# An RWKV-7 / pooling step on one core: output projection weights split by output tile

## The diff under test

A unit is split by output tile: part 0 holds the 128 columns of the even tile, part 1 those of the odd one, each over all eight input blocks. A part is split when the tile before with the same half of the buffer is done. Tile A2 moves ahead of YU, A3 ahead of the mean, and the variance behind A4. VectorE's bias and gate of the second token half, and ScalarE's high parts of it, move up to the samples' read-out and the tiles A0 and A1.

```diff
 def pe_out_unit(pe, name):
     wait_free(pe, j)
     ...
+    pe.wait_ge(whi_half, 2 * g + m % 2 + 1)
+    pe.wait_ge(wlo_half, 2 * g + m % 2 + 1)
     for k in range(KT):
-        if m % 2 == 0 and k in (0, 4):
-            pe.wait_ge(whi_half, 2 * g + k // 4 + 1)
-            pe.wait_ge(wlo_half, 2 * g + k // 4 + 1)
...
 # order on TensorE
-GY A0 tG A1 U YU smean A2 A3 svar SS0 A4 A5 SS1 SS2 A6 A7 SS3 TO0 B0 ...
+GY A0 tG A1 U A2 YU A3 smean SS0 A4 svar A5 SS1 SS2 A6 A7 SS3 TO0 B0 ...
...
+def act_wo_part(eng, n, e):
+    u, cols = U_WO + n, slice(e * P, (e + 1) * P)
+    eng.wait_ge(raw_loaded[u % 2], 16 * ((u + 1) // 2))
+    wait_filled(eng, js("AB"[(n - 1) // 4] + str(2 * ((n - 1) % 4) + e)) if n else J_STO)
+    act(WHI[0][:, :, cols], RAW[u % 2][:, :, cols], ACT.Copy).then_inc(whi_half, 1)
...
+def dve_wo_part(eng, n, e):
+    ...
+    eng.wait_ge(whi_half, 2 * n + e + 1)
+    tt(WLO[0][:, :, cols], RAW[u % 2][:, :, cols], WHI[0][:, :, cols].bitcast(F32), SUB).then_inc(wlo_half, 1)
...
 # ScalarE, after the read-out's copy
-tG out, split 1, U out, masked_uv 0, squares, masked_uv 1, split 2, root,
-masked_uv 2, high(1, 0..7), split 3, masked_uv 3, samples' high, split 4, ...
+high(1, 0..3), part 1.0, tG out, high(1, 4..7), part 1.1, U out, masked_uv 0, part 2.0,
+masked_uv 1, part 2.1, squares, masked_uv 2, part 3.0, root, part 3.1, masked_uv 3,
+samples' high, part 4.0, part 4.1, ...
 # VectorE, after the low parts of the first half
-GY out, out A0 A1, split 1, YU out, mean, decayed 0, biased(1), out A2 A3, split 2, summed 0,
-gated(1), scale, low(1, 0..3), decayed 1, low(1, 4..7), out A4 A5, split 3, decayed 2, summed 1,
-decayed 3, summed 2, samples' low, out A6 A7, split 4, ...
+biased(1), GY out, gated(1, 0..3), out A0, gated(1, 4..7), part 1.0, low(1, 0..3), out A1, decayed 0,
+part 1.1, low(1, 4..7), out A2, YU out, decayed 1, part 2.0, out A3, mean, part 2.1, decayed 2,
+summed 0, out A4, decayed 3, part 3.0, scale, out A5, part 3.1, summed 1, summed 2, samples' low,
+out A6, part 4.0, out A7, part 4.1, ...
```

More of the change, by code:

```diff
@@ L64 @@
 SMP_JOBS = ("s0t0", "s0t1", "s0t2", "s0t3", "Q", "M", "tV", "tBK", "bonus", "P2", "XT2", "gate0", "gate1", "gate2", "gate3",
-            "gate4", "gate5", "gate6", "gate7", "YT", "GY", "A0", "tG", "A1", "U", "YU", "smean", "A2", "A3", "svar", "SS0",
-            "A4", "A5", "SS1", "SS2", "A6", "A7", "SS3", "TO0", "B0", "B1", "TO1", "TO2", "B2", "B3", "TO3", "B4", "B5",
+            "gate4", "gate5", "gate6", "gate7", "YT", "GY", "A0", "tG", "A1", "U", "A2", "YU", "A3", "smean", "SS0", "A4",
+            "svar", "A5", "SS1", "SS2", "A6", "A7", "SS3", "TO0", "B0", "B1", "TO1", "TO2", "B2", "B3", "TO3", "B4", "B5",
             "norm1", "B6", "B7")
@@ L1014, in pe_samples @@
             mm.then_inc(filled, 2)
+            pe_out_unit(pe, "A2")
             j = js("YU")
@@ L1041, in out_rows @@
                                        S0T[q][:, g].rearrange("p b v -> p (b v)")) for g in range(KT)])
+            pe_out_unit(pe, "A3")
             sample_mean()
-            pe_out_unit(pe, "A2")
-            pe_out_unit(pe, "A3")
-            sample_var()
             sums(0)
             pe_out_unit(pe, "A4")
+            sample_var()
             pe_out_unit(pe, "A5")
@@ L1284, in act_half_split @@
             u = U_F0 + f
-            b = u % 2 if f >= 0 else 0
+            b = u % 2
             wait_split(eng, u)
@@ L1288, in act_half_split @@
                 act(WHI[b][:, 4 * e:4 * e + 4], RAW[u % 2][:, 4 * e:4 * e + 4], ACT.Copy).then_inc(whi_half, 1)
-        def act_wo_split(eng, n):
-            act_half_split(eng, n - WO_U)
+        def act_wo_part(eng, n, e):
[3 more added lines that the diff above has]
+            act(WHI[0][:, :, cols], RAW[u % 2][:, :, cols], ACT.Copy).then_inc(whi_half, 1)
         def act_copy_out(eng, j, dst, src, func=ACT.Copy, scale=1.0):
@@ L1476, in high @@
                 act(GHI[:, k, 256 * h:256 * h + 256], R[:, k, 256 * h:256 * h + 256], ACT.Copy).then_inc(gn_hi, 1)
-            act_wo_split(eng, 0)
+            act_wo_part(eng, 0, 0)
+            act_wo_part(eng, 0, 1)
             for k in range(KT):
@@ L1483, in act_samples @@
             act(SM["GT"][:], bank(j, 1)[:, 0:KT * NS].rearrange("p (a b) -> p a b", a=KT), ACT.Copy).then_inc(emptied[j % 4], 1)
[L1484 to L1488, removed]
             def masked_uv(q):
@@ L1501, in out_rows @@
                 act_copy_out(eng, js(f"TO{q}"), rows2(SO[q][:]), both(js(f"TO{q}")))
+            for k in range(4):
+                high(1, k)
+            act_wo_part(eng, 1, 0)
+            act_copy_out(eng, js("tG"), rows2(SM["G"][:]), both(js("tG"))[0:NS])
+            for k in range(4, KT):
+                high(1, k)
+            act_wo_part(eng, 1, 1)
+            j = js("U")
+            act_copy_out(eng, j, SM["UV"][0:NS].rearrange("s (g p v) -> s p g v", g=KT, p=2),
+                         both(j)[0:NS].rearrange("s p (g v) -> s p g v", g=KT))
             masked_uv(0)
+            act_wo_part(eng, 2, 0)
+            masked_uv(1)
+            act_wo_part(eng, 2, 1)
             wait_emptied(eng, js("smean"))
             act(GQS[:], R[:, :, SEQ:T], ACT.Square).then_inc(gn_smp, 1)
-            masked_uv(1)
-            act_wo_split(eng, 2)
+            masked_uv(2)
+            act_wo_part(eng, 3, 0)
             j = js("svar")
@@ L1510, in act_samples @@
             act(GRS[:], s8(j), ACT.Sqrt, bias=CC["eps"][:, 1:2], scale=1.0 / HD).then_inc(emptied[j % 4], 2)
[L1511 to L1514, removed]
+            act_wo_part(eng, 3, 1)
             masked_uv(3)
@@ L1517, in act_samples @@
             act(GHI[:, :, SEQ:T], R[:, :, SEQ:T], ACT.Copy).then_inc(gn_hi, 1)
-            act_wo_split(eng, 4)
+            act_wo_part(eng, 4, 0)
+            act_wo_part(eng, 4, 1)
             out_rows(0)
@@ L1523, in act_samples @@
                 act_gained(eng, k)
-            act_wo_split(eng, 5)
+            act_wo_part(eng, 5, 0)
+            for k in range(4, 6):
+                act_gained(eng, k)
+            act_wo_part(eng, 5, 1)
             out_rows(1)
             out_rows(2)
-            for k in range(4, KT):
+            for k in range(6, KT):
                 act_gained(eng, k)
-            act_wo_split(eng, 6)
+            act_wo_part(eng, 6, 0)
+            act_wo_part(eng, 6, 1)
             out_rows(3)
-            act_wo_split(eng, 7)
+            act_wo_part(eng, 7, 0)
+            act_wo_part(eng, 7, 1)
             j = js("norm1")
@@ L1750, in dve_half_split @@
                 tt(WLO[b][:, ks], RAW[u % 2][:, ks], WHI[b][:, ks].bitcast(F32), SUB).then_inc(wlo_half, 1)
-        def dve_wo_split(eng, n):
-            dve_half_split(eng, n - WO_U)
+        def dve_wo_part(eng, n, e):
+            u, cols = U_WO + n, slice(e * P, (e + 1) * P)
+            eng.wait_ge(raw_loaded[u % 2], 16 * ((u + 1) // 2))
+            eng.wait_ge(whi_half, 2 * n + e + 1)
+            tt(WLO[0][:, :, cols], RAW[u % 2][:, :, cols], WHI[0][:, :, cols].bitcast(F32), SUB).then_inc(wlo_half, 1)
         def dve_wo_out(eng, *names):
@@ L2167, in dve_samples @@
                 gated(0, k)
-            dve_wo_split(eng, 0)
+            dve_wo_part(eng, 0, 0)
+            dve_wo_part(eng, 0, 1)
             for k in range(KT):
                 low(0, k)
+            for k in range(KT):
+                biased(1, k)
             need("DC")
@@ L2189, in summed @@
                     tt(st, st, bank(j, h), ADD).then_inc(emptied[j % 4], 1)
-            dve_wo_out(eng, "A0", "A1")
-            dve_wo_split(eng, 1)
+            for k in range(4):
+                gated(1, k)
+            dve_wo_out(eng, "A0")
+            for k in range(4, KT):
+                gated(1, k)
+            dve_wo_part(eng, 1, 0)
+            for k in range(4):
+                low(1, k)
+            dve_wo_out(eng, "A1")
+            decayed(0)
+            dve_wo_part(eng, 1, 1)
+            for k in range(4, KT):
+                low(1, k)
+            dve_wo_out(eng, "A2")
             wait_filled(eng, js("YU"))
@@ L2195, in dve_samples @@
             tt(R[:, :, tok], R[:, :, tok], s8(js("YU")), ADD).then_inc(emptied[js("YU") % 4], 2)
+            decayed(1)
+            dve_wo_part(eng, 2, 0)
+            dve_wo_out(eng, "A3")
             sample_mean()
[L2197 to L2201, removed]
+            dve_wo_part(eng, 2, 1)
+            decayed(2)
             summed(0)
-            for k in range(KT):
-                gated(1, k)
+            dve_wo_out(eng, "A4")
+            decayed(3)
+            dve_wo_part(eng, 3, 0)
             sample_scale()
[L2206 to L2213, removed]
+            dve_wo_out(eng, "A5")
+            dve_wo_part(eng, 3, 1)
             summed(1)
-            decayed(3)
             summed(2)
@@ L2218, in dve_samples @@
             tt(GLO[:, :, SEQ:T], R[:, :, SEQ:T], GHI[:, :, SEQ:T].bitcast(F32), SUB).then_inc(gn_lo, 1)
-            dve_wo_out(eng, "A6", "A7")
```

(23 more changed lines are left out.)

## What the kernel has to compute

```python
S, y = wkv7_scan(wkv_prev, r_h, decay, k_h, v_h, -kk, kk * a_h)   # the samples start from a state
mu = jnp.mean(y, axis=-1, keepdims=True)
var = jnp.mean(jnp.square(y - mu), axis=-1, keepdims=True)
y = ((y - mu) * lax.rsqrt(var + GN_EPS)).reshape(B, T, D) * gn_w + gn_b
y = y + bonus.reshape(B, T, D)
out = (y * g) @ w_o                                               # 1024 x 1024
...
x = x + out
x = x + jnp.square(jax.nn.relu(rmsnorm(x) @ ffn_w1)) @ ffn_w2
```

## Baseline

| | before |
|---|---|
| time, median of 3 runs | 1404.22 us |
| the profiled execution's own span | 1400.3 us |
| TensorE busy | 1352.9 us (97%) |
| VectorE busy | 898.2 us (64%) |
| ScalarE busy | 659.3 us (47%) |
| output projection's matmuls (L647), first start to last | 505.7 to 588.4 us |
| chain that ended last: L647's share | 3.9% |
| chain that ended last: FFN's matmuls (L1096) | 55% |

### Profiler output for the unedited kernel

One profiled execution on the slowest core, in us unless ns is written; L12 is line 12 of the kernel. 1 busy time (PEld: TensorE's weight loads), 2 busy tenths in 40 slices (PEclk: granted clock), 3 DMA queues, 4 the chain that ended last, 5 costly groups with the idle time before them and its releaser, 6 DMA issues.

```text
span 1400.3 us, 33514 instructions
## 1 busy us (share of the span) xinstructions
PE 1352.9 (97%) x14880; PEld 1315.6 (94%) x14880; DVE 898.2 (64%) x1170; ACT 659.3 (47%) x893; POOL 29.3 (2%) x28
## 2 busy tenths in 40 slices
PE   6999998999999898999999999999999999999998
PEld 4899998988989898999999999999999999999997
DVE  6855258696976658576556667756677767555553
ACT  3533236464655545464444544434544545543443
POOL 0000002020110000000000000000000000000000
PEclk8999999999999989999999999999999999999999
DMA  4323200000041213675555544454555555546551
GB/s 129 109 92 111 76 1 4 3 3 3 3 56 37 69 62 95 187 232 188 186 181 181 172 161 151 157 167 159 168 184 165 177 169 178 168 160 185 167 165 64
DMA packets 178704, 172.41 MB, mean 123 GB/s; under 512 B 22656, under 2 KB 176584, under 8 KB 178562
## 3 DMA queue, kind: packets, MB, share of 16 engines
q1 hardware_dynamic: 178562, 170.28, 38.6%
HBM read 165.09 MB, written 5.18 MB: 122 GB/s over the span
## 4 chain that ended last, share of the span: by engine, by line
PE 91%; DVE 4%; ACT 2%; issue 1%; DMA 0%; ACTq 0%; SPq 0%; DVEq 0%
PE ps L1096 55%; PE ps L601 11%; PE ps L682 7%; PE ps L647 4%; PE ps L630 2%; PE ps L849 1%; PE ps L1121 1%; PE ps L858 1%; PE ps L695 1%; PE ps L801 1%; PE ps L997 1%; DVE wkv_P1T L2006 1%; PE ps L923 1%; PE ps L763 1%; PE ps L717 1%
## 5 line engine op out<-in xcount | busy, mean ns | idle before, releaser
L1288 ACT ACTIVATE w_hi<-w_raw 128x1024 fp32r<-128x1024 f32 x272 | 273.3, 1053 | 450.1 <-PE ps L1096 417.0
L1750 DVE TENSOR_TENSOR w_lo<-w_raw,w_hi 128x1024 fp32r<-128x1024 f32 x272 | 321.1, 1222 | 60.5 <-ACT w_hi L1288 60.2
L1096 PE MATMUL ps<-hidden_hi,w_hi 128*128 128x256 f32 (+1 forms) x1024 | 297.7, 291 | 0.1
L1096 PE MATMUL ps<-xs_hi,w_hi 128*128 128x256 f32 (+1 forms) x1024 | 296.4, 289 | 0.0
L1096 PE MATMUL ps<-hidden_lo,w_hi 128*128 128x256 f32 (+1 forms) x1024 | 295.8, 289 | 0.0
L1096 PE MATMUL ps<-xs_lo,w_hi 128*128 128x256 f32 (+1 forms) x1024 | 295.6, 289 | 0.0
L1096 PE MATMUL ps<-hidden_hi,w_lo 128*128 128x256 f32 (+1 forms) x1024 | 294.3, 287 | 0.0
L1096 PE MATMUL ps<-xs_hi,w_lo 128*128 128x256 f32 (+1 forms) x1024 | 294.2, 287 | 0.0
L1096 PEld LDWEIGHTS ps<-hidden_hi,w_hi 128*128 128x128 f32 x1024 | 193.0, 188 | 2.1 <-DVE hidden_lo L2431 1.8
L1096 PEld LDWEIGHTS ps<-hidden_lo,w_hi 128*128 128x128 f32 x1024 | 192.9, 188 | 0.3
L1096 PEld LDWEIGHTS ps<-xs_hi,w_hi 128*128 128x128 f32 x1024 | 192.8, 188 | 0.2
(11 more groups left out here) (370 smaller groups left out, 1926.4 us busy)
## 6 DMA issues: line engine op xcount, KB each, us to landing
w_raw<-in_ffn_w SPq DMA_DIRECT2D x128, 1024.0 KB, 5.2
w_raw<-in_rwkv_w_rkv SPq DMA_DIRECT2D x12, 1024.0 KB, 5.4
w_raw<-in_rwkv_w_o SPq DMA_DIRECT2D x8, 1024.0 KB, 5.0
x_rows<-in_x_prompt SPq DMA_DIRECT2D x4, 512.0 KB, 5.3
smp_state_rows<-in_state_wkv SPq DMA_DIRECT2D x8, 256.0 KB
out_wkv_sample<-smp_state_out SPq DMA_DIRECT2D x8, 256.0 KB
out_y_prompt<-y_rows SPq DMA_DIRECT2D x4, 512.0 KB
pool_w_whole<-in_pool_w SPq DMA_DIRECT2D x1, 1024.0 KB, 7.8
```

The source lines that it names most:

```text
L1096: mm = nc.tensor.matmul(bank(j, m)[:, 0:w], wt[:, k, m * P:(m + 1) * P], xt, start=(k == 0 and wt is wh and xt is xh), stop=(k == KT - 1 a ...
L1288: act(WHI[b][:, 4 * e:4 * e + 4], RAW[u % 2][:, 4 * e:4 * e + 4], ACT.Copy).then_inc(whi_half, 1)
L1750: tt(WLO[b][:, ks], RAW[u % 2][:, ks], WHI[b][:, ks].bitcast(F32), SUB).then_inc(wlo_half, 1)
```

## Forecast, written ahead of the run

TensorE was taken to set the end from 505 to 589 us. Idle time of 8.86 us and slow pairs of 2.96 us summed to 11.8 us, so 1404.2 - 11.8 = 1392.4 us, range 1389.5 to 1396.5.

## Timing with the edit

The kernel now needs 0.94% less time.

The changed kernel takes 1391.98 us (median of 4 runs, 1388.65 to 1393.49) against 1404.62 us before (median of 4, 1404.02 to 1405.74): a ratio of 0.9906, 95% interval 0.9892 to 0.9920, 12.6 us less. The forecast was 1392.4 us in 1389.5 to 1396.5.

A forecast was written before the change was run, and what follows sets the result against it.

The forecast's parts named there:

- TensorE's idle time in four stretches: Between 505 and 589 us, TensorE's waits of 1.92, 4.79, 0.66 and 1.49 us can be taken out, 8.86 us.
- the excess of two slow pairs of tiles: Pairs after the two long waits take 7.22 us against 5.74 us warm; without idle time before them, 2.96 us saved.
- That TensorE stands while ScalarE and VectorE split the next unit: Before every second output tile, TensorE was said to wait for the next 1 MB weight unit, one buffer serving all.
- That gating the second half costs nothing: Moved gating was said to fill VectorE's gaps while the samples are read, 5.04 of 11.00 us busy; no cost.
- The prediction's cover: Each half split gets one whole tile, 2.87 us, plus small products, against about 1.0 us ScalarE and 1.2 us VectorE.
- 1.5 us if the two state sums brought the clock down: The two sums ahead of A6 might still lower the clock, bringing back some 1.5 us.
- A0 stayed slow, as said: TensorE's first output tile was expected to stay slow, as before the change.
- The strongest way to the other side: ScalarE and VectorE fall behind with fourteen half splits, 14 tiles wait 1 us each, about 1407 us; slower given 0.03.

## Afterwards

### Why the prediction was right, and where its reasons were not

The time came out as forecast, 1391.98 us against 1392.4 us. The prediction added up TensorE's idle time in four stretches, 8.86 us, and the excess of two slow pairs of tiles (A2 with A3, A6 with A7, 7.22 us each against 5.74 us), 2.96 us, and the change took nearly all of both out. The sum did not need the cause of each wait; the causes that the prediction gave were partly wrong. It put all the waits down to the split of the weights, which alone is worth about 4 us, and gave the moved gating no gain and TensorE's new order no price. That the rest went as well is owed to these two parts of the same change, and so far the number was right by luck.

The main cause is the place of the second token half's gating on VectorE, more than the split of the weights. With that gating moved early alone, the rest as before, the kernel took 1399.41 us against 1404.82 us, and the stretch from the read-out to the FFN 77.07 instead of 83.20 us, 6.13 us less. With the split by tile alone that stretch was 79.24 us, 3.96 us less. With TensorE's old order of tiles put back into the changed kernel it was 73.63 instead of 70.55 us, 3.08 us more. The parts do not simply add up to the 12.65 us of all three. Taken out of the changed kernel one at a time, the gating cost 8.64 us, the split 4.33 us and the order 3.08 us, 16.05 us in all; and with the gating late, the split with the new order took no less than the split alone (79.19 and 79.24 us). In these runs the new order paid only with the gating early.

The points in turn:

- That TensorE stands while ScalarE and VectorE split the next unit was the wrong reading of the largest wait, 4.79 us before A6. The chain went through VectorE: 3.26 us of gating and 2 x 1.42 us of low parts, 6.1 us in all, stood ahead of reading out A4 and of the split. Without them that wait was gone although the unit was still split by input half behind both tiles. The same wait had a second lock, the PSUM bank of A4: matmuls that nobody reads, put behind it, started at 543.01 us, when VectorE's read of that bank, begun at 542.62 us, was done.
- The 1.92 us of idle time ahead of A2 were no wait for the split either. Between A1 and A2 stood the samples' products U and YU and their mean: the trace has 1.3 us for the copy of U on ScalarE and 0.7 us for the addition of YU on VectorE, and both waits stayed with the split by tile alone. They went when A2 and A3 were put between those products. Only the waits in the last two stretches, before B2 and B4 (0.66 and 1.49 us), were what the prediction called them.
- That gating the second half costs nothing was true and far too little. It was said of the place to which the work goes, where VectorE was busy 5.04 of 11.00 us; the gain came from the place that it left.
- The split by tile is worth about 4 us: 3.96 us added to the old order, 4.33 us taken from the new one. The prediction's cover, one tile of multiplying behind which the other half is split, holds: in the changed kernel A2's half of the weights was ready at 517.56 us and A2 began at 519.93 us, 2.4 us later; the forecast was about 2 us.
- The idle time went whole. The prediction added up 8.86 us over four stretches; after the change TensorE is busy throughout those stretches. What the sum left out was small: 0.30 and 0.48 us of idle time in the stretches of 527 to 536 and 572 to 582 us, and the pairs B2, B3 and B4, B5, which went from 6.65 and 6.63 us to 6.38 us each.
- The slow pairs were slow because TensorE idled before them: with the idle time filled by matmuls that nobody reads, and the same waits, they took 5.67 and 5.89 us instead of 7.22 us. This term came out as 1.12 + 1.31 = 2.4 us instead of 2.96 us, since A2 and A3 behind U and YU took 3.05 us each, and A6, A7 together 5.91 us, not 2.87 us a tile.
- The prediction feared 1.5 us if the two state sums brought the clock down. They did not: 3.64 us of small products, then A6, A7 in 5.91 us at granted clock 1.00. A0 stayed slow, as said (5.05 us).
- The strongest way to the other side, engines that fall behind with fourteen half splits, did not happen: the chain from the read-out to the FFN holds only TensorE.

### What to carry to other kernels

When TensorE waits for a weight split, follow the engine that makes it further back: work in its queue that nobody needs yet may be the true cause, and moving that work was worth more (6.1 us) than a finer split (4 us). A forecast made from idle time can be right on the total while the parts are misassigned; changing one part at a time settles it, and adding a part to the old kernel and taking it from the new one can give different worths (6.13 and 8.64 us for the gating). Read the stage in the trace when the runs spread as widely as the effect.

### What the runs showed of the hardware

In this kernel's read-out, small matmuls brought the clock down although TensorE never idled. With a tile put into the middle of the read-out, the 64x64 matmuls with 8 columns in its second half kept TensorE busy for 3.00 of 3.00 us while the granted clock went to 0.55, and the full tile behind them ran at 0.50, the 1.2 GHz level, and took 4.89 us instead of 2.86 us for the tile after it. Not every run of small matmuls did so: behind 3.64 us of state sums the clock stayed at 1.00. Six full matmuls behind every 32 small ones did not bring a fallen clock back (0.50 from 500 to 518 us), while 24 full ones in a row did: the clock was 0.50 up to 506.40 us and 0.85 over the tile's last stretch, 506.40 to 508.00 us.

Pairs of tiles were slow behind idle time as well. Behind a wait of 4.8 us the pair A6, A7 took 7.22 us; with unread matmuls in that wait, 5.89 us. The Trainium skill (TensorE: Matmul & The Clock Gate, "Why this matters for your kernels") advises against idle gaps between bursts of matmuls. The trace agrees for this pair; the read-out shows a fall without a gap. The pair A2, A3 was slow behind two shorter waits, of 1.3 and 0.7 us with small products between them, and went from 7.22 to 5.67 us when unread matmuls filled these.

Code that no kernel here changed also met different clocks: the stretch from 400 to 440 us had 1.00 in the execution before and 0.91 in the one after, worth 3.0 us. Whole spans of single executions are for this reason a poor measure of a change of a few us.
